# HGRN2's small score matmuls in four pieces inside the next weight fill instead of in one block between two fills

**Profiler page.** How to read it: one execution, slowest core, us unless ns; L and a number is a source line. 1 busy time by engine, 2 the same in 40 slices (tenths; PEclk the granted TensorE clock), 3 DMA queues, 4 the chain that set the end, 5 groups by cost and what they waited for, 6 DMA issues and landing times.

```text
span 908.3 us, 15484 instructions
## 1 busy us (share of the span) xinstructions
PE 894.9 (99%) x6436; PEld 784.3 (86%) x6436; DVE 617.7 (68%) x767; ACT 503.8 (55%) x732; POOL 310.8 (34%) x118
## 2 busy tenths in 40 slices
PE   8999999999999999999999999999999999999997
PEld 6998986888888878999999998877788788888886
DVE  4986747888884256757798766663324689999623
ACT  6543747444454356755656575555545566666533
POOL 4000001666664410000000007646783166666542
PEclk9999999999999999999999999999999999999999
DMA  9693463555555544545535334544454365555551
GB/s 354 225 295 107 151 232 136 212 186 185 188 189 211 199 146 180 186 158 194 206 142 187 141 101 159 183 144 156 163 194 156 132 232 193 191 194 194 183 188 47
DMA packets 32295, 163.95 MB, mean 180 GB/s; under 512 B 9154, under 2 KB 11602, under 8 KB 13794
## 3 DMA queue, kind: packets, MB, share of 16 engines
q1 hardware_dynamic: 32018, 162.62, 52.1%
q10 hardware_dynamic: 144, 0.26, 0.1%
q0 software_dynamic: 64, 0.08, 0.0%
HBM read 161.40 MB, written 1.57 MB: 179 GB/s over the span
## 4 chain that ended last, share of the span: by engine, by line
PE 91%; DVE 3%; ACT 2%; DMA 2%; POOL 1%; issue 1%; SPq 1%; DVEq 0%; ACTq 0%
PE ring L1738 19%; PE acc L1873 17%; PE ring L2227 12%; PE ring L1772 9%; PE acc L1772 9%; PE ring L1819 6%; PE ring L1776 5%; PE acc L1776 4%; DMA raw<-wstream 2%; PE acc L1925 1%; DVE w_lo L1160 1%; PE acc L2082 1%; PE acc L1886 1%; ACT w_hi L724 1%; PE ring L1849 1%; PE ring L1757 1%
## 5 line engine op out<-in xcount | busy, mean ns | idle before, releaser
L724 ACT CAST w_hi<-raw 128x1024 fp32r<-128x1024 f32 x284 | 297.0, 1052 | 316.3 <-PE ring L1738 78.4
L671 POOL TENSOR_TENSOR w_lo<-raw,w_hi 128x1024 fp32r<-128x1024 f32 x101 | 290.4, 2878 | 352.2 <-ACT w_hi L724 352.0
L1160 DVE TENSOR_TENSOR w_lo<-raw,w_hi 128x1024 fp32r<-128x1024 f32 x183 | 236.5, 1303 | 122.8 <-ACT w_hi L724 113.4
L1738 PE MATMUL ring<-h,w_hi 128*128 128x256 f32 x960 | 174.4, 284 | 1.3 <-issue 1.0
L1738 PEld LDWEIGHTS ring<-h,w_hi 128*128 128x128 f32 x960 | 149.7, 192 | 1.5 <-issue 1.3
L1738 PE MATMUL ring<-h,w_lo 128*128 128x256 f32 x480 | 135.8, 283 | 0.0
L1738 PEld LDWEIGHTS ring<-h,w_lo 128*128 128x128 f32 x480 | 92.1, 192 | 1.0 <-issue 1.0
L1873 PE MATMUL acc<-w_hi,ff 128*128 128x512 f32 x340 | 91.1, 390 | 0.0
L1772 PE MATMUL ring<-h,w_hi 128*128 128x512 f32 x352 | 88.1, 392 | 0.0
L1772 PE MATMUL acc<-h,w_hi 128*128 128x512 f32 x336 | 84.6, 394 | 0.0
L695 POOL TENSOR_SCALAR_AFFINE_SELECT toep_t<-toep_t 64x2304 f32<-64x2304 f32 x2 | 5.7, 2848 | 224.3 <-DMA toep_t<-toep 224.1
(11 more groups left out here) (291 smaller groups left out, 1359.5 us busy)
## 6 DMA issues: line engine op xcount, KB each, us to landing
raw<-wstream SPq DMA_DIRECT2D x142, 1024.0 KB, 4.9
u<-uconv SPq DMA_DIRECT2D x4, 426.0 KB, 9.8
toep_t<-toep SPq DMA_DIRECT2D x16, 96.0 KB, 3.2
x<-x_tok SPq DMA_DIRECT2D x2, 512.0 KB, 5.2
mem<-mem_tok SPq DMA_DIRECT2D x1, 1024.0 KB, 11.1
w_ple<-wproj SPq DMA_DIRECT2D x1, 1024.0 KB, 7.1
decay<-decay_tab SPq DMA_DIRECT2D x1, 768.0 KB, 6.5
out_t<-y SPq DMA_DIRECT2D x3, 256.0 KB, 2.1
```

The lines of the kernel that those rows point to most:

```text
L671: nc.gpsimd.tensor_tensor(w_lo[:, u % UNITS], unit_of_raw(u), as_f32(w_hi[:, u % UNITS]), ALU.subtract).then_inc(lo_ready["pool"], 1)
L724: nc.scalar.copy(w_hi[:, u % UNITS], unit_of_raw(u)).then_inc(hi_ready, 1)
L1160: V.tensor_tensor(w_lo[:, u % UNITS], unit_of_raw(u), as_f32(w_hi[:, u % UNITS]), ALU.subtract).then_inc(lo_ready["dve"], 1)
L1738: last = mm(dst, w[a], src[:, b, kt], start=n == 0 and i == 0, stop=n == kts - 1 and i == 2)
```

**Timings so far.**

- median of three runs: 909.87 us
- the profiled execution: time, span: 910.12 us, 908.3 us
- TensorE busy: 894.9 us (99%)
- VectorE busy: 617.7 us (68%)
- ScalarE busy: 503.8 us (55%)
- GpSimd busy: 310.8 us (34%)
- TensorE's share of the chain that ended last: 91%
- granted TensorE clock, mean: 0.999
- records of small matmuls: diagonal, levels of 1 to 16 tokens, of 32 and 64: 128, 640, 192

**Task.**

```python
def gla_chunk_scan(q, k, v, log_f):
    ...
    def step(S, inp):
        qc, kc, vc, gc = inp
        cum = jnp.cumsum(gc, axis=2)
        diff = cum[:, :, :, None, :] - cum[:, :, None, :, :]
        decay = jnp.where(tri, jnp.exp(jnp.where(tri, diff, 0.0)), 0.0)
        scores = jnp.einsum('bhtk,bhsk,bhtsk->bhts', qc, kc, decay)
        o = jnp.einsum('bhts,bhsv->bhtv', scores, vc) + jnp.einsum('bhtk,bhkv->bhtv', qc * jnp.exp(cum), S)
        ...
def second_block(x, mem, ...):
    h = rmsnorm_2(x, norm_mix[l])
    (hq, hi, hff, hfb, hg, nq, nk, nv, cq, g_hg, g_na, g_ca) = split_cols(h @ w_in[l])
    y_hg = hgrn2_branch(hq, hi, hff, hfb, hg, ...)
    ...
```

**Patch.** The small matmuls of the diagonal and of each level are no longer issued behind the fill that `DIAGONAL_AFTER` or `LEVEL_AFTER` names, but in the first tile of the next fill: two heads each before its weight blocks 0, 2, 4 and 6. The waits of a level stand ahead of each piece, and the semaphore `sc_done` is raised by the last piece. The cross products keep their place behind fill 13, which now holds level 6. VectorE's and ScalarE's programs are as before.

```diff
--- before.py
+++ after.py
@@ -522,6 +522,7 @@
         def level_bank(i):
             return sc[(i + 1) % 4]
 
+        SIDE_NAMES = ("hi", "hg", "nq", "nk", "nv", "cq")
         SIDE_FILLS = [(name, j) for name, j, _, _ in FILLS if name in ("hi", "hg", "nq", "nk", "nv", "cq")]
 
         LEVEL_AFTER = {1: 0, 3: 1, 5: 2, 7: 3, 9: 4, 11: 5, 12: 6}
@@ -1803,7 +1804,7 @@
 
             def pair(name, j, src, kts=KT, ready=None, turn=0):
                 b = open_fill(name, j)
-                tile_out(b[:, 0], src, kts, ready if j == 0 else None, turn)
+                tile_out(b[:, 0], src, kts, ready if j == 0 or name in SIDE_NAMES else None, turn)
                 tile_out(b[:, 1], src, kts, None, turn)
 
             def token_pair(name, j, src, between=None):
@@ -2045,17 +2046,19 @@
             def tile(t, hd, tt):
                 return t[:, hd, tt * P:tt * P + P]
 
-            def diagonal():
+            def diagonal(heads):
+
                 pe.wait_ge(ksum_ready, HG // 2)
-                for hd in range(HG):
+                for hd in heads:
                     for tt in range(2):
                         c = 32 * (2 * hd + tt)
                         for lo in range(0, P, 32):
                             t = slice(tt * P + lo, tt * P + lo + 32)
                             last = mm(sc[0][lo:lo + 32, c:c + 32], ksum[:, hd, t], q_s[:, hd, t], start=True, stop=True)
-                last.then_inc(sc_done, 1)
-
-            def level(i):
+                if hd == HG - 1:
+                    last.then_inc(sc_done, 1)
+
+            def level(i, heads):
 
                 b = LEVELS[i]
                 w = max(b, 32)
@@ -2131,14 +2135,16 @@
                 last.then_inc(hg_spread, 1)
 
             for e, (name, j) in enumerate(SIDE_FILLS):
+                def small_pieces(n, behind=e - 1):
+                    if n % 2 == 0 and behind == DIAGONAL_AFTER:
+                        diagonal(range(n, n + 2))
+                    if n % 2 == 0 and behind in LEVEL_AFTER:
+                        level(LEVEL_AFTER[behind], range(n, n + 2))
+
                 if name in ("hi", "nv"):
-                    token_pair(name, j, h)
+                    token_pair(name, j, h, {(0, n): lambda n=n: small_pieces(n) for n in range(KT)})
                 else:
-                    pair(name, j, h)
-                if e == DIAGONAL_AFTER:
-                    diagonal()
-                if e in LEVEL_AFTER:
-                    level(LEVEL_AFTER[e])
+                    pair(name, j, h, ready=small_pieces)
                 if e == CROSS_AFTER:
                     cross()
                     wait_read(pe, "hi", 3)
```

**Effect.** Slower: a run takes 0.87% more time than it did.

The changed kernel takes 918.71 us (median of six runs, 918.51 to 918.98) against 910.84 us for the kernel before (six runs, 909.6 to 912.29): 1.0087 times as long, 95% interval 1.0074 to 1.01. It is slower, by less than 1% but clear of the noise. The spans of the two profiled executions are 917.1 and 908.3 us, 8.8 us apart.

What follows compares the result with a forecast made beforehand. The prediction took TensorE's queue to bound the stretch: 6 us for 24 changes plus 2.3 us of waits made 8.3 us, taken as 7.6 since part might hide, so 917.5 us, range 913.5 to 920.5.

Steps and rivals of the forecast that it cites:

- the size of a change: On TensorE, one change from large matmuls to small ones and back, read round the diagonal: about 0.25 us.
- the discount: On TensorE, part of a change may hide behind the large matmuls: 7.6 us taken instead of the sum of 8.3.
- The main cause: First term, in TensorE's queue: eight blocks split into 32 pieces add 24 changes there and back, 6 us.
- The second cause: Second term, levels 32 and 64: the later last piece delays VectorE's `grow`, so TensorE waits, together 2.3 us more.
- The prediction's opening: TensorE bounds this stretch: its waits run from fill to fill, and no other engine gives it slack.
- one way to a faster kernel: Issue-bound pieces behind long matmuls hide about half of the eight blocks' 11 us: near 907 us; chance of faster 0.04.

**Why the prediction was right, and where it was off.**

The prediction said 917.5 us, 7.6 us slower. Measured are 918.71 us, 7.9 us over the 910.84 of the kernel before in the same comparison. The direction and both causes held; the size of a change was too small, the discount was wrong, and the total came as near as it did partly by luck.

**The main cause: 24 more changes from large matmuls to small ones and back, 0.29 us each, 7 us.** TensorE is 98 to 99% busy and the small blocks stand in its one queue, so what they cost shows in full. One block of the diagonal cost 1.42 us, four pieces of it 2.3 us. With the blocks left whole but issued as late as the change's last piece, the kernel took 912.47 us; with two pieces, the last in that same place, 914.24 us; with four, 918.71. Between two and four pieces the late place is the same, and so are both waits for VectorE, 1.5 and 1.2 us (the whole block has the second alone), so 4.5 us come from 16 more pieces (in the traces 4.6: the stretch from the diagonal to the cross products takes 97.33 us with four pieces and 92.71 with two). With only the diagonal and the levels up to 16 tokens split it took 914.1 us against 909.85, and its trace has 5.3 us for 18 more pieces with no new wait. The prediction took 0.25 us for a change and read it round one block: the small matmuls start 0.09 us late and the second large one 0.10 us late, which makes 0.19; the gap of about 0.1 us between the last small start and the first large one belongs to it in full. The term was mis-sized: 6 us where 7 were measured.

**The second cause: a later last piece makes a longer loop with VectorE, and two waits, 2.7 us.** The prediction put the waits at 1.3 and 1.2 us where there had been one of 0.2 to 0.3. They are 1.5 and 1.2 us. The second of these is right by two errors that cancel: the last piece of the 64-token level ended 5.3 us into its fill instead of 4.9, and the fill lasted 9.0 us instead of 8.6. The prediction's opening, that the chain runs from fill to fill of TensorE, leaves this out: ahead of that level's block the chain of waits of the kernel before already ran through ScalarE and VectorE, from 519.33 to 526.51; that is why a later last piece there became a wait at once. That the levels up to 16 tokens hide it, because two fills lie between them, holds as well: no trace has TensorE wait there for a level's decays. The arithmetic that found it is worth copying: the place of the last piece in the fill, plus the 4.9 us that VectorE takes, against the end of the fill.

**The step that failed was the discount.** The sum was 8.3 us; the prediction took 7.6, since part of a change may hide behind the large matmuls. Nothing hid: each added change cost 0.29 us, more than the undiscounted 0.25, and a piece cost the same 0.58 us in the kernel and, without any wait, among other large matmuls.

**What kept the total near is luck: an idle that the prediction didn't mention, and the comparison's own noise.** Between the diagonal and the cross products the trace of the kernel before has 0.96 us under "issue", in which TensorE stands with no releaser shown; the changed kernel's has none. The account of the profiled executions is 24 changes, 7.0 us; 2.7 us of waits less the 0.3 of before; less the 0.96: 8.4 of the 8.77 us by which this stretch grew. The 7.9 us of the medians are less again; beside later runs the kernel before took 910.11 and 909.85 us, and against these the change is 8.6 and 8.9 us slower. Kernels with all blocks whole had idles of 0.96, of 2.04, of 0.6, 0.5 and 0.25, and of 0.1 us in this stretch, one with pieces at neighbouring weight blocks 0.73, three others with pieces none.

The traces point to what this idle is, though no run tests it. The instruction queue q8 fetches 16 KB at a time, 51 times in the kernel before. That fits TensorE's 12 872 matmul and weight-load records, some 252 a fetch, and a whole block of a level is 256 such records. Each of the six idles of 0.25 us or more ends 2.2 to 2.5 us after a fetch began: in the kernel before the fetch began at 507.11 and the large matmuls went on at 509.50, and with whole late blocks it was 507.64 and 510.01. So TensorE most likely stood without instructions, since the fetch came late. Dense small matmuls alone don't do it: after other fetches up to 273 records started in the same 2.4 us with no idle. Whether the pieces prevent it, or it falls where it falls, stays open.

**The prediction's one way to a faster kernel, small matmuls bound by their issue that would hide behind large ones, is refuted** by the same 0.58 us: four pieces cost 2.3 us and one block 1.42.

**What in a change costs.** Single pieces, put between large matmuls and read by the distances of starts, gave: float32 with all 128 columns, nothing beyond the matmuls; fp32r (the type of the large ones) with 32 columns, nothing; float32 with 32 or with 64 columns, 0.33 us; float32 with 32 rows, 0.38 us. It is paid between float32 neighbours with all columns just so (2.37 us for a group whose matmuls take 0.89, 0.25 and 0.89), and with 256 moving columns as with 32. Between fp32r neighbours of 32 columns it is 0.24 us (1.44 us for 0.47, 0.25 and 0.47). So neither the data type alone nor the width alone makes it; it is float32 on a part of the array. The weight loads of two of these pieces show where it goes (PEld is the load, PE the matmul): first the float32 piece with 32 columns, four matmuls in one place, between large ones, then the fp32r piece with 32 columns.

```profile
449.79 0.19 PEld L1738 LDWEIGHTS ring<-h,w_lo 128*128 128x128 f32 x1
450.12 0.33 PEld L2051 LDWEIGHTS acc<-con 128*32 128x32 f32 x8
450.48 0.30 PEld L1738 LDWEIGHTS ring<-h,w_hi 128*128 128x128 f32 x2
```

```profile
450.12 0.44 PE L2051 MATMUL acc<-con 128*32 128x32 f32 x8
450.49 0.50 PE L1738 MATMUL ring<-h,w_hi 128*128 128x256 f32 x2
```

```profile
384.17 0.46 PEld L2056 LDWEIGHTS acc<-h,w_hi 128*32 128x32 f32 x4
384.64 0.31 PEld L1738 LDWEIGHTS ring<-h,w_hi 128*128 128x128 f32 x2
```

```profile
384.29 0.64 PE L2056 MATMUL acc<-h,w_hi 128*32 128x256 f32 x4
384.76 0.40 PE L1738 MATMUL ring<-h,w_hi 128*128 128x256 f32 x2
```

The fp32r piece's first load starts 0.12 us ahead of its matmul, at 384.17 for 384.29, and so does the next large one's, at 384.64 for 384.76. At the float32 piece load and matmul start together, at 450.12, and again at the return, at 450.48 and 450.49. At the float32 pieces with 32 columns spread over the array (392.00) and with 32 columns between float32 neighbours (397.88 and 397.89) it is the same. At the float32 piece with all columns, which pays nothing, the load stays ahead (399.10 for 399.22). So the loads stop running ahead at both borders where the price is paid. The Trainium skill's page "TensorEngine Tiling (Array Packing)", under Key Properties, says that changing the tiling mode, not just the tile, drains TensorE. By that rule, the trace agrees at the float32 borders, 0.3 us for the way there and back; for the fp32r piece with 32 columns no drain shows, 0.46 us for four matmuls of 0.12 us, and there the measurement decides. Nor does the rule settle the 0.24 us between fp32r and float32 pieces whose records have the same form, 128*32. Whether the fp32r ones ran in another mode than their records suggest, and why they are exempt, no run here shows; the cause of the 0.33 us is placed at the borders by experiment, and the drain as its mechanism is argued.

**What to carry to other kernels.**

On an engine that is busy to 99%, as TensorE is here, splitting small work and setting it between large work gave nothing; count the borders first. Take the cost of one change from a place in the trace where it already stands, from the start that was due to the first start back in step, and multiply; the discount for work that might hide was wrong here. Then look at who waits for the last piece: where the loop through another engine has less slack than the delay, the wait comes on top.

**What the runs showed of the hardware that was not expected.**

- A group of float32 matmuls on 32 columns or 32 rows pays 0.33 to 0.38 us for its two borders, between large fp32r matmuls, and the same width in fp32r, or float32 on all columns, pays none.
- A change of width inside such a group (32 to 64 columns) costs too, but less: the piece with both widths took 1.19 us. By the slope of 0.19 us in 24 records the 32-column part is about 0.25 us, and by that of the 64-column pieces, 1.40 us in 48 records, the 64-column part is 0.47 us. With 0.33 for the outer borders that leaves some 0.14 us.
- Idle of 0.25 to 2 us under "issue", with no releaser, stands in this stretch in some executions and not in others; it ended 2.2 to 2.5 us after a fetch on the instruction queue began, in all six places. Single comparisons of a microsecond between profiled executions have to be freed of it.
